# Forgetting attention: the last row tile's exponentials in other pieces, and turns that wait for the piece with their keys

## The chip, the cores and the metric

One core of one Trainium2 chip runs the whole kernel. The metric is device time in microseconds (us) from launch to end. Three runs of the kernel before gave 2520.92, 2524.76 and 2529.96 us, median 2524.76.

## The reference

The kernel computes one streaming-encoder block on 2048 frames and 16 meta tokens of width 1024: layer norm, one projection, sliding-window attention (8 heads), forgetting attention (8 heads), output projection, a mixture of 32 experts. The change lies in the forgetting attention alone:

```
for i in range(lp // Q_BLOCK):                      # 128 queries at a time
    lo, hi = i * Q_BLOCK, (i + 1) * Q_BLOCK
    s = einsum('bqhd,bkhd->bhqk', q[:, lo:hi], k[:, :hi]) * (HEAD_DIM ** -0.5)
    s = s + cum[:, :, lo:hi, None] - cum[:, :, None, :hi]
    mask = (idx[None, :hi] <= idx[lo:hi, None]) & key_valid[None, :hi]
    p = softmax(where(mask, s, -inf), axis=-1)
    outs.append(einsum('bhqk,bkhd->bqhd', p, v[:, :hi]))
```

So query tile i (0 to 15) sees 16 meta keys and 128 (i + 1) others, 2064 for the last one.

## The kernel before

The program is a row of phases on one core. `phase_forget` works through 32 units (h, g): head h, and group g of four query tiles 4g to 4g+3, called j = 0 to 3 below. A head is four units, g = 0, 1, 2, 3, which have 5, 9, 13 and 17 blocks of keys (first the 16 meta keys, `b == TILES`, then 128 keys each).

Two streams are interleaved. For the unit ahead, n + 1:
- PE `scores` (L1474, L1475, mask L1477) fills one of three banks of `ps_r` with one row chunk of up to 512 keys.
- DVE `maxima` (L1404) adds the cumulative bias, writes the row into `s` and keeps its maximum; `tops` (L1412) takes the maximum of the tile.
- ACT `exponential` (L1343) runs exp in place over a piece of the row and sums it into `part`. `row_pieces(i)` gives the pieces: one up to 1040 keys (i up to 7), else two halves.

For the unit now, n, and each of its blocks k:
- PE `turn` (L1490) transposes up to four 128-wide squares of `s`, one for each j, into one of four banks `ps_t`. It first waits until `p_lo` of block k - 4 is done. At a unit's first block it waits, before the square of each j, for all pieces of tile j.
- ACT `probabilities_high` (L1350) makes `p_hi`, DVE `probabilities_low` (L1417) makes `p_lo`.
- PE `values` (L1501, L1502) multiplies the block four behind the turned one. For a unit's first block it also waits for `oT_out`: ACT's `copy_output` (L1356) must have emptied `ps_o` of the unit before. `turn_back` (L1509) follows, then DVE `divide` (L1430).

During g = 1 and g = 2 the next head's keys, queries and values are split into high and low parts: ACT `split_high` (k L1324, q L1329, v L1334), DVE `split_low` (k L1381, q L1385, v L1389).

Nothing is scheduled at run time. `steps()` gives every step a place between 0 and 1 within the unit, sorts by it, and each engine issues its own share of this one list in that order. The rule for exponentials spreads the pieces of a tile over a short stretch behind its last row chunk:

```
events += [(rate * (done + 0.8) + 0.14 * SPREAD * (i + 0.5) / len(mine), "exp", r)
           for i, r in enumerate(mine)]
```

Blocks are at (i + 0.5) / count, splits at (i + 0.5) / count of those of their unit.

Of the kernel before, what the change touches and what calls it, by code (L numbers as in the profile page):

```python
# [19 lines left out]
P = 128  # L20
# [3 lines left out]
META = 16  # L24
TOK = SEQ + META
TILES = SEQ // P
# [32 lines left out]
def wait(engine, sem, value):  # L59

    if isinstance(value, int) and value <= 0:
        return
    engine.wait_ge(sem, value)
# [1046 lines left out]
def row_pieces(i):  # L1110

    keys = P * (i + 1) + META
    half = keys // 2 // P * P
    return [(0, keys)] if keys <= 8 * P + META else [(0, half), (half, keys - half)]


def phase_forget(nc, sems, ident, t):
# [16 lines left out]
    with ExitStack() as ctx:  # L1134
        m = Space(nc, ctx, "fox", sems)
        GROUPS4 = TILES // 4
# [11 lines left out]
        rows_before, pieces_before, blocks_before = [0], [0], [0]  # L1148
        for n, (h, g) in enumerate(units):
            rows += [(n, j, c, key, width) for j in range(4) for c, (key, width) in enumerate(row_chunks(4 * g + j))]  # L1150
            pieces += [(n, j, c, key, width) for j in range(4) for c, (key, width) in enumerate(row_pieces(4 * g + j))]
            blocks.append((n, TILES, META, 0))
            blocks += [(n, b, P, P * max(0, b - 4 * g)) for b in range(4 * g + 4)]
            rows_before.append(len(rows))
            pieces_before.append(len(pieces))
            blocks_before.append(len(blocks))
        copy_at = {blocks_before[n + 1] + LAG: n for n in range(UNITS - 1)}
        back_at = {blocks_before[n + 1] + LAG + 1: n for n in range(UNITS - 1)}
        row_at = [[sum(P * (4 * g + i + 1) + META for i in range(j)) for j in range(5)] for g in range(GROUPS4)]
# [13 lines left out]
        s = [m.sb(f"s{i}", [P, row_at[GROUPS4 - 2 + i][4]]) for i in range(2)]  # L1173
        mx = [m.sb(f"mx{g}", [P, 4, g + 2]) for g in range(GROUPS4)]
        ntop = m.sb("ntop", [P, 2, 4])
        part = [m.sb(f"part{g}", [P, 4, 2]) for g in range(GROUPS4)]
        total = m.sb("total", [P, 2, 4])
        inv = m.sb("inv", [P, 2, 4])
        p_hi = m.sb("p_hi", [P, P_SLOTS, SBT], F32R)
# [25 lines left out]
        probs = m.sem("probs")  # L1205
# [17 lines left out]
        def steps():  # L1223

            SPREAD = 0.7
            for n in range(-1, UNITS):
                events = []
                if n + 1 < UNITS:  # L1230
                    g = units[n + 1][1]
                    ahead = range(rows_before[n + 1], rows_before[n + 2])
                    rate = SPREAD / len(ahead)
                    events += [(rate * (i + 0.5), "scores", r) for i, r in enumerate(ahead)]
                    for j in range(4):
                        done = sum(len(row_chunks(4 * g + i)) for i in range(j + 1))
                        events.append((rate * (done + 0.4), "tops", 4 * (n + 1) + j))
                        mine = [r for r in range(pieces_before[n + 1], pieces_before[n + 2]) if pieces[r][1] == j]
                        events += [(rate * (done + 0.8) + 0.14 * SPREAD * (i + 0.5) / len(mine), "exp", r)
                                   for i, r in enumerate(mine)]  # L1240
                if n < 0:
                    events += [(0.5 + 0.01 * i, "split", (0, what, which)) for i, (what, which) in enumerate(SPLITS)
                               if (what, which) not in (("k", 0), ("q", 0))]
                if n >= 0:
                    now = range(blocks_before[n], blocks_before[n + 1])
                    events += [((i + 0.5) / len(now), "block", k) for i, k in enumerate(now)]
                    head, g = units[n]
                    if g in (1, 2) and head + 1 < B_HEADS:
                        mine = SPLITS[4 * (g - 1):4 + 6 * (g - 1)]
                        events += [((i + 0.5) / len(mine), "split", (head + 1, *one)) for i, one in enumerate(mine)]  # L1250
                for _, what, which in sorted(events, key=lambda event: event[0]):
                    yield what, which
# [202 lines left out]
        @block.tensor  # L1455
        def _(pe):
            def score_bank(use):
                place = ring_of[use]
                if place >= R_BANKS:
                    what, which = ring[place - R_BANKS]  # L1460
                    pe.wait_ge(biased if what == "row" else o_ready, which + 1)
                return ps_r[place % R_BANKS]

            def scores(r):
                n, j, c, key, width = rows[r]
                h, g = units[n]
                i, u = 4 * g + j, h % 2
                if j == 0 and c == 0:
                    pe.wait_ge(k_split, PIECES * h + g + 1)
                    pe.wait_ge(q_split, PIECES * h + g + 1)  # L1470
                bank = score_bank(("row", r))
                out, queries, keys = bank[:, 0:width], slice(i * P, (i + 1) * P), slice(key, key + width)
                last = key + width == P * (i + 1) + META
                nc.tensor.matmul(out, q_two[:, u, queries], k_hi[:, u, keys], start=True, stop=False)  # L1474
                done = nc.tensor.matmul(out, q_two[:, u, queries], k_lo[:, u, keys], start=False, stop=not last)  # L1475
                if last:
                    done = nc.tensor.matmul(bank[:, width - P:width], ident_r[:], future_r[:],  # L1477
                                            start=False, stop=True)
                done.then_inc(rows_done, 1)

            def turn(k):
                n, b, keys, skip = blocks[k]
                g = units[n][1]
                wait(pe, p_split, k + 1 - T_BANKS)
                out = ps_t[k % T_BANKS]
                for j in range(skip // P, 4):
                    if b == TILES:
                        pe.wait_ge(probs, pieces_before[n] + sum(len(row_pieces(4 * g + i)) for i in range(j + 1)))
                    at = row_at[g][j] + (0 if b == TILES else META + b * P)
                    done = nc.tensor.transpose(out[0:keys, j * P:(j + 1) * P], s[g % 2][:, at:at + keys], ident[:])  # L1490
                done.then_inc(p_turned, 1)

            def values(k):
                n, b, keys, skip = blocks[k]
                h, g = units[n]
                u, slot, out = h % 2, k % P_SLOTS, ps_o[:, skip:SBT]
                if b == TILES:
                    pe.wait_ge(v_split, 2 * (h + 1))
                    wait(pe, oT_out, n)
                pe.wait_ge(p_split, k + 1)  # L1500
                nc.tensor.matmul(out, v_two[0:keys, u, b], p_hi[0:keys, slot, skip:SBT], start=b == TILES, stop=False)  # L1501
                nc.tensor.matmul(out, v_two[0:keys, u, b], p_lo[0:keys, slot, skip:SBT], start=False, stop=b == 4 * g + 3  # L1502
                                 ).then_inc(pv_done, 1)

            def turn_back(n):
                pe.wait_ge(oT_out, n + 1)
                bank = score_bank(("back", n))
                for j in range(4):
                    done = nc.tensor.matmul(bank[:, j * P:j * P + HD], oT[:, n % 2, j * P:(j + 1) * P], pair_sum[:],  # L1509
                                            start=True, stop=True)  # L1510
                done.then_inc(o_turned, 1)

            pe.wait_ge(masks_ready, 2)
            pe.wait_ge(cleared, GROUPS4 + 1)
            for what, which in steps():
                if what == "block":
                    turn(which)
                    for k in (which - LAG - 1, which - LAG):
                        held = k > 0 and blocks[k][1] == TILES
                        if k >= 0 and held == (k < which - LAG):  # L1520
                            values(k)
                    if which in back_at:
                        turn_back(back_at[which])
                elif what == "scores":
                    scores(which)
            for k in range(len(blocks) - LAG, len(blocks)):
                values(k)
            turn_back(UNITS - 1)
# [1004 lines left out]
def hybrid_block_kernel(nc, t):  # L2533

    with ExitStack() as ctx:
# [6 lines left out]
        with ExitStack() as early:  # L2542
# [3 lines left out]
            phase_project(nc, ctx, ident, t, gates)  # L2546
            phase_window(nc, ctx, ident, t, gates)
        phase_forget(nc, ctx, ident, t)
        keep = Space(nc, ctx, "keep", ctx)
        logits = keep.sb("logits", [P, TILES, N_GROUPS + N_EXPERTS])  # L2550
# [37 lines left out]
```

## Time and profile before

| what | value |
|---|---|
| median of three runs | 2524.76 us |
| the profiled execution's own time | 2522.01 us |
| its span, first to last instruction | 2519.9 us |
| mean granted TensorE clock | 0.94 of full speed |
| PE, DVE, ACT busy over the span | 87%, 67%, 60% |
| forgetting attention | from 717 to 1283 us of the span |
| PE, DVE, ACT busy in it | 509.6, 461.6, 402.0 of 566 us |

The pattern of one head repeats every 68 to 70 us. A row of the timeline gives the start, the length, engine, line, operation, output and inputs; in brackets stands how long the engine was idle before it, and what ended that.

### The profile page before, as it was taken

Reading aid. Unit: us, or ns where it says so; the run is one execution under the profiler, and the core shown is the slowest. Engines: PE = TensorE matmul, PEld = TensorE weight load, DVE = VectorE, ACT = ScalarE, POOL = GpSimd, SP = SyncE. Lnnn points to the kernel's source line nnn. Section 1 sums busy time; section 2 is a strip of 40 time slices with the busy share of each in tenths; the row PEclk is TensorE's granted clock in tenths of the full one; section 3 lists DMA queues with packets and bytes.
Section 4 is the critical chain, followed back from the end, with each engine's and each line's share of the span. In section 5 each row is a group of like instructions: output and inputs, shape, how many; then the busy total and the mean of one; then the engine's idle time right before and its main releaser. Section 6 shows DMA issues by size and latency. Waiting matters only on the chain. (4 is left out here: it accounts for less than half of the span.)

```text
span 2519.9 us, 35973 instructions
## 1 busy us (share of the span) xinstructions
PE 2200.0 (87%) x11294; PEld 1783.4 (71%) x11294; DVE 1700.5 (67%) x3112; ACT 1504.0 (60%) x2389; POOL 331.3 (13%) x436
## 2 busy tenths in 40 slices
PE   7999899758859999999979995599999999999970
PEld 6778788635547777777858884487888888888860
DVE  5323231166658888888843333889999999999976
ACT  4323241266646777776743432477888888788866
POOL 0111111100000000000000000112222222222211
PEclk9999999979979999999989997799999999999995
DMA  6425352252252222211043331799878779999837
GB/s 196 174 100 157 121 180 84 75 133 77 68 129 66 66 68 68 68 39 36 9 149 134 145 137 59 255 368 322 270 239 274 251 250 316 326 313 300 272 93 283
DMA packets 210506, 420.06 MB, mean 167 GB/s; under 512 B 36264, under 2 KB 86776, under 8 KB 209496
## 3 DMA queue, kind: packets, MB, share of 16 engines
q1 hardware_dynamic: 177352, 314.15, 36.6%
q0 software_dynamic: 32016, 103.26, 14.2%
q10 hardware_dynamic: 1032, 1.31, 0.4%
q8 instruction: 57, 0.93, 0.2%
q14 instruction: 49, 0.40, 0.1%
HBM read 437.12 MB, written 86.39 MB: 208 GB/s over the span
## 5 line engine op out<-in xcount | busy, mean ns | idle before, releaser
L2343 DVE TENSOR_TENSOR moe_w_lo<-fetch_w_raw,moe_w_hi 128x1024 fp32r<-128x1024 f32 x376 | 435.4, 1218 | 12.1 <-ACT moe_w_hi L2272 11.9
L2272 ACT ACTIVATE moe_w_hi<-fetch_w_raw 128x1024 fp32r<-128x1024 f32 x376 | 369.1, 1053 | 75.7 <-DMA fetch_w_raw<-in_w_e_up_dram 39.2
L2397 PE MATMUL moe_ps_gu<-moe_w_hi,moe_xT_hi 128*128 128x512 f32 x736 | 293.2, 398 | 4.5 <-DVE moe_xT_lo L2354 4.5
L2399 PE MATMUL moe_ps_gu<-moe_w_hi,moe_xT_lo 128*128 128x512 f32 x736 | 288.9, 393 | 0.0
L2398 PE MATMUL moe_ps_gu<-moe_w_lo,moe_xT_hi 128*128 128x512 f32 x736 | 288.5, 392 | 0.0
L1350 ACT ACTIVATE fox_p_hi<-fox_ps_t 128x512 fp32r<-128x512 f32 (+4 forms) x352 | 181.3, 531 | 108.5 <-PE fox_ps_t L1490 107.7
L1417 DVE TENSOR_TENSOR fox_p_lo<-fox_ps_t,fox_p_hi 128x512 fp32r<-128x512 f32 (+4 forms) x352 | 211.0, 611 | 28.8 <-ACT fox_p_hi L1350 27.3
L1490 PE MATMUL fox_ps_t<-ident,fox_s 128*128 128x128 f32 (+1 forms) x1216 | 200.0, 279 | 29.6 <-ACT fox_s L1343 18.7
L2349 DVE TENSOR_TENSOR moe_d_lo<-fetch_d_raw,moe_d_hi 128x1024 fp32r<-128x1024 f32 x184 | 213.0, 1221 | 10.3 <-ACT moe_d_hi L2280 10.1
L1404 DVE CUSTOM_DVE_ANT_0 fox_s<-fox_ps_r,fox_ncum 128x512 f32<-128x512 f32 (+4 forms) x352 | 193.7, 569 | 21.1 <-PE fox_ps_r L1475 14.0
L1343 ACT ACTIVATE fox_s<-fox_s,fox_ntop 128x144 f32<-128x144 f32 (+5 forms) x192 | 173.4, 904 | 46.8 <-DVE fox_ntop L1412 46.4
L1490 PEld LDWEIGHTS fox_ps_t<-ident,fox_s 128*128 128x128 f32 (+1 forms) x1216 | 141.2, 137 | 75.6 <-ACT fox_s L1343 27.2
L410 ACT ACTIVATE proj_qk_out<-proj_ps_chunk 128x512 f32<-128x512 f32 x52 | 31.1, 598 | 259.7 <-PE proj_ps_chunk L624 254.2
L2280 ACT ACTIVATE moe_d_hi<-fetch_d_raw 128x1024 fp32r<-128x1024 f32 x184 | 179.4, 1058 | 0.0
L622 PE MATMUL proj_ps_chunk<-proj_hT_hi,proj_w_hi 128*128 128x512 f32 x416 | 164.5, 395 | 8.7 <-ACT proj_qk_out L410 8.3
L1474 PE MATMUL fox_ps_r<-fox_k_hi,fox_q_two 128*128 128x512 f32 (+4 forms) x352 | 140.6, 399 | 35.3 <-DVE fox_q_two L1385 14.0
L499 DVE TENSOR_TENSOR proj_w_lo<-proj_w_raw,proj_w_hi 128x2048 fp32r<-128x2048 f32 (+1 forms) x28 | 59.9, 2139 | 155.8 <-ACT proj_w_hi L402 155.8
L2397 PEld LDWEIGHTS moe_ps_gu<-moe_w_hi,moe_xT_hi 128*128 128x128 f32 x736 | 139.4, 189 | 33.6 <-DVE moe_xT_lo L2354 3.5
L624 PE MATMUL proj_ps_chunk<-proj_hT_hi,proj_w_lo 128*128 128x512 f32 x416 | 162.8, 391 | 0.0
L623 PE MATMUL proj_ps_chunk<-proj_hT_lo,proj_w_hi 128*128 128x512 f32 x416 | 162.8, 391 | 0.0
L1501 PE MATMUL fox_ps_o<-fox_p_hi,fox_v_two 128*128 128x512 f32 (+4 forms) x352 | 160.5, 456 | 1.9 <-issue 1.8
L2399 PEld LDWEIGHTS moe_ps_gu<-moe_w_hi,moe_xT_lo 128*128 128x128 f32 x736 | 139.3, 189 | 30.2
(312 smaller groups left out, 5002.9 us busy)
## 6 DMA issues: line engine op xcount, KB each, us to landing
fetch_w_raw<-in_w_e_gate_dram SPq DMA_DIRECT2D x192, 512.0 KB
fetch_w_raw<-in_w_e_up_dram SPq DMA_DIRECT2D x192, 512.0 KB
fetch_d_raw<-in_w_e_down_dram SPq DMA_DIRECT2D x92, 1024.0 KB
proj_w_raw<-in_w_in_dram SPq DMA_DIRECT2D x24, 1024.0 KB, 5.2
proj_xt<-in_x_dram SPq DMA_DIRECT2D x16, 512.0 KB
h<-proj_hrow POOLq DMA_DIRECT2D x16, 512.0 KB, 3.4
win_q_raw<-qT SPq DMA_DIRECT2D x32, 256.0 KB, 4.0
mix_o<-o SPq DMA_DIRECT2D x16, 512.0 KB, 4.4
```

The costliest lines, as they stand in the source:

```text
L1343: nc.scalar.activation(here, here, ACT.Exp, bias=ntop[:, n % 2, j:j + 1], accum_out=part[g][:, j, c:c + 1]).then_inc(probs, 1)
L1350: nc.scalar.activation(p_hi[0:keys, k % P_SLOTS, skip:SBT], ps_t[k % T_BANKS][0:keys, skip:SBT], ACT.Copy).then_inc(p_high, 1)
L1404: nc.vector.tensor_tensor_reduce(out=s[g % 2][:, at:at + width], in0=ps_r[ring_of["row", r] % R_BANKS][:, 0:width], in1=ncum[:, h % 2, key ...
L1417: nc.vector.tensor_tensor(p_lo[0:keys, k % P_SLOTS, skip:SBT], ps_t[k % T_BANKS][0:keys, skip:SBT], p_hi[0:keys, k % P_SLOTS, skip:SBT].bi ...
L1490: done = nc.tensor.transpose(out[0:keys, j * P:(j + 1) * P], s[g % 2][:, at:at + keys], ident[:])
L2272: nc.scalar.activation(w_hi[:, k], w_raw[:, k].rearrange("p j n -> p (j n)"), ACT.Copy).then_inc(gu_high, 1)
L2280: nc.scalar.activation(d_hi[:, k], d_raw[:, k], ACT.Copy).then_inc(dn_high, 1)
L2343: nc.vector.tensor_tensor(w_lo[:, k], w_raw[:, k].rearrange("p j n -> p (j n)"), w_hi[:, k].bitcast(F32), ALU.subtract).then_inc(gu_split, 1)
L2349: nc.vector.tensor_tensor(d_lo[:, k], d_raw[:, k], d_hi[:, k].bitcast(F32), ALU.subtract).then_inc(dn_split, 1)
L2397: nc.tensor.matmul(out, xT_hi[:, slot, k], w_hi[:, k, cols], start=k == 0, stop=False)
L2398: nc.tensor.matmul(out, xT_hi[:, slot, k], w_lo[:, k, cols], start=False, stop=False)
L2399: done = nc.tensor.matmul(out, xT_lo[:, slot, k], w_hi[:, k, cols], start=False, stop=k == KT - 1)
```

## The change

Only tile j = 3 of each unit gets other pieces. In keys:

| unit | tile i | pieces before | pieces now |
|---|---|---|---|
| g = 0 | 3 | 528 | 528 |
| g = 1 | 7 | 1040 | 528, 512 |
| g = 2 | 11 | 768, 784 | 528, 1024 |
| g = 3 | 15 | 1024, 1040 | 528, 768, 768 |

A turn of the first block waits for all pieces of tiles 0 to 2 as before, but of tile 3 only for the piece with the meta keys. The turn of block b = 4 (its first key is 528), and in g = 3 also of b = 10 (key 1296), waits for the piece that begins there.

```diff
     keys = P * (i + 1) + META
     half = keys // 2 // P * P
-    return [(0, keys)] if keys <= 8 * P + META else [(0, half), (half, keys - half)]
+    if i % 4 == 3:
+        cuts = [0, 4 * P + META] + ([10 * P + META] if i == 15 else []) + [keys]
+    else:
+        cuts = [0, keys] if keys <= 8 * P + META else [0, half, keys]
+    return [(at, to - at) for at, to in zip(cuts, cuts[1:]) if to > at]
...
-        part = [m.sb(f"part{g}", [P, 4, 2]) for g in range(GROUPS4)]
+        part = [m.sb(f"part{g}", [P, 4, 3]) for g in range(GROUPS4)]
...
                 for j in range(skip // P, 4):
-                    if b == TILES:
-                        pe.wait_ge(probs, pieces_before[n] + sum(len(row_pieces(4 * g + i)) for i in range(j + 1)))
-                    at = row_at[g][j] + (0 if b == TILES else META + b * P)
+                    key = 0 if b == TILES else META + b * P
+                    mine = row_pieces(4 * g + j)
+                    if b == TILES or j == 3 and key in [first for first, width in mine]:
+                        before = pieces_before[n] + sum(len(row_pieces(4 * g + i)) for i in range(j))
+                        needed = len(mine) if j < 3 else sum(first <= key for first, width in mine)
+                        pe.wait_ge(probs, before + needed)
+                    at = row_at[g][j] + key
                     done = nc.tensor.transpose(out[0:keys, j * P:(j + 1) * P], s[g % 2][:, at:at + keys], ident[:])
```

On PE, DVE, POOL and SP every instruction stays in its place. On ACT there are 16 exponentials more (208 for 192), and since the places of pieces depend on their number, the order moves in g = 2. Lines of the changed kernel are 4 higher on ACT (L1343 is L1347 there).

ACT at the end of unit g = 2 of head 1, before (`fox_s` is the exponential, `fox_p_hi` the high part of a turned block, `fox_k_hi` and `fox_q_two` the splits of the next head's keys and queries):

```order
L1350 ACTIVATE fox_p_hi<-fox_ps_t 128x512 x2
L1324 ACTIVATE fox_k_hi<-fox_k_raw 128x512
L1343 ACTIVATE fox_s,fox_part<-fox_s,fox_ntop 128x1024
L1343 ACTIVATE fox_s,fox_part<-fox_s,fox_ntop 128x1040
L1350 ACTIVATE fox_p_hi<-fox_ps_t 128x384
L1350 ACTIVATE fox_p_hi<-fox_ps_t 128x256
L1329 ACTIVATE fox_q_two<-fox_q_raw 128x512
L1350 ACTIVATE fox_p_hi<-fox_ps_t 128x128
```

The same place on ACT now:

```order
L1354 ACTIVATE fox_p_hi<-fox_ps_t 128x512 x2
L1347 ACTIVATE fox_s,fox_part<-fox_s,fox_ntop 128x528
L1328 ACTIVATE fox_k_hi<-fox_k_raw 128x512
L1347 ACTIVATE fox_s,fox_part<-fox_s,fox_ntop 128x768
L1354 ACTIVATE fox_p_hi<-fox_ps_t 128x384
L1347 ACTIVATE fox_s,fox_part<-fox_s,fox_ntop 128x768
L1354 ACTIVATE fox_p_hi<-fox_ps_t 128x256
L1333 ACTIVATE fox_q_two<-fox_q_raw 128x512
L1354 ACTIVATE fox_p_hi<-fox_ps_t 128x128
```

The key split has moved from ahead of the tile's exponentials to behind the first of them, and the third exponential lies between two blocks' high parts.

ACT at the end of unit g = 0 of head 2, before:

```order
L1350 ACTIVATE fox_p_hi<-fox_ps_t 128x256
L1343 ACTIVATE fox_s,fox_part<-fox_s,fox_ntop 128x1040
L1356 ACTIVATE fox_oT<-fox_ps_o 128x512
L1350 ACTIVATE fox_p_hi<-fox_ps_t 128x128
L1350 ACTIVATE fox_p_hi<-fox_ps_t 16x512
```

The same place on ACT now:

```order
L1354 ACTIVATE fox_p_hi<-fox_ps_t 128x256
L1347 ACTIVATE fox_s,fox_part<-fox_s,fox_ntop 128x528
L1347 ACTIVATE fox_s,fox_part<-fox_s,fox_ntop 128x512
L1360 ACTIVATE fox_oT<-fox_ps_o 128x512
L1354 ACTIVATE fox_p_hi<-fox_ps_t 128x128
L1354 ACTIVATE fox_p_hi<-fox_ps_t 16x512
```

Both new pieces stand ahead of the output copy `fox_oT`, where one stood. At the end of g = 1 the two exponentials (768 and 784, now 528 and 1024) keep their places.

## Rows read from the trace of the kernel before

**Rows 1.** Windows view, 100 us of the forgetting attention: window, length, engines' busy time, PEclk.

```profile
900.00:1000.00 100.00, 91.93 (x544) 72.88 (x543) 84.22 (x245) 72.79 (x152) 4.51 (x6) 0.97 0.29 72
```

**Rows 2.** Waits view, 717 to 1290 us: us in total, times, longest.

```profile
PE fox_ps_t L1490 <- ACT fox_s L1343: 18.7, 16, 2.4
```

**Rows 3.** Timeline, end of g = 0 in head 4: start, length, engine, operation.

```profile
1014.41 0.49 PE L1490 MATMUL fox_ps_t<-ident,fox_s 128*16 128x128 f32 x3
1015.00 1.16 ACT L1343 ACTIVATE fox_s<-fox_s,fox_ntop 128x1040 f32<-128x1040 f32 x1 [1.01 <-DVE fox_ntop L1412]
1016.16 0.58 ACT L1356 ACTIVATE fox_oT<-fox_ps_o 128x512 f32<-128x512 f32 x1
1016.30 0.28 PE L1490 MATMUL fox_ps_t<-ident,fox_s 128*16 128x128 f32 x1 [1.41 <-ACT fox_s L1343]
1016.83 0.46 PE L1501 MATMUL fox_ps_o<-fox_p_hi,fox_v_two 16*128 16x512 f32 x1 [0.25 <-issue]
```

**Rows 4.** Lines view by form, 717 to 1290 us: count, busy us, mean ns.

```profile
L1343 ACT ACTIVATE fox_s<-fox_s,fox_ntop 128x768 f32<-128x768 f32 x16 | 15.0, 938 | 7.9 <-DVE fox_ntop L1412 7.9
...
L1343 ACT ACTIVATE fox_s<-fox_s,fox_ntop 128x528 f32<-128x528 f32 x8 | 5.8, 728 | 1.5 <-DVE fox_ntop L1412 1.5
L1343 ACT ACTIVATE fox_s<-fox_s,fox_ntop 128x512 f32<-128x512 f32 x8 | 5.8, 722 | 2.8 <-DVE fox_ntop L1412 2.8
```

**Rows 5.** Timeline, end of g = 1 in head 4.

```profile
1032.23 0.94 ACT L1343 ACTIVATE fox_s<-fox_s,fox_ntop 128x768 f32<-128x768 f32 x1 [0.74 <-DVE fox_ntop L1412]
...
1034.24 0.28 PE L1490 MATMUL fox_ps_t<-ident,fox_s 128*16 128x128 f32 x1 [0.76 <-ACT fox_s L1343]
...
1034.36 0.67 ACT L1334 ACTIVATE fox_v_two<-fox_v_raw 128x576 fp32r<-128x576 f32 x1
...
1035.07 0.76 DVE L1389 TENSOR_TENSOR fox_v_two<-fox_v_raw,fox_v_two 128x576 fp32r<-128x576 f32 x1 [1.81 <-ACT fox_v_two L1334]
...
1036.08 0.68 DVE L1404 CUSTOM_DVE_ANT_0 fox_s<-fox_ps_r,fox_ncum 128x512 f32<-128x512 f32 x1
...
1036.82 0.19 PEld L1474 LDWEIGHTS fox_ps_r<-fox_k_hi,fox_q_two 128*128 128x128 f32 x1 [0.44 <-DVE fox_mx L1404]
```

**Rows 6.** Timeline, end of g = 2 in head 4.

```profile
1054.02 0.63 ACT L1324 ACTIVATE fox_k_hi<-fox_k_raw 128x512 fp32r<-128x512 f32 x1
...
1054.99 1.15 ACT L1343 ACTIVATE fox_s<-fox_s,fox_ntop 128x1024 f32<-128x1024 f32 x1 [0.35 <-DVE fox_ntop L1412]
...
1055.47 0.68 DVE L1381 TENSOR_TENSOR fox_k_lo<-fox_k_raw,fox_k_hi 128x512 fp32r<-128x512 f32 x1
...
1056.07 0.68 DVE L1417 TENSOR_TENSOR fox_p_lo<-fox_ps_t,fox_p_hi 128x512 fp32r<-128x512 f32 x1
1056.14 1.15 ACT L1343 ACTIVATE fox_s<-fox_s,fox_ntop 128x1040 f32<-128x1040 f32 x1
...
1056.81 0.90 PE L1490 MATMUL fox_ps_t<-ident,fox_s 128*16 128x128 f32 x4 [0.40 <-DVE fox_p_lo L1417]
...
1057.29 0.74 ACT L1350 ACTIVATE fox_p_hi<-fox_ps_t 128x384 fp32r<-128x384 f32 x2
...
1057.92 0.62 ACT L1329 ACTIVATE fox_q_two<-fox_q_raw 128x512 fp32r<-128x512 f32 x1
...
1058.58 0.69 DVE L1385 TENSOR_TENSOR fox_q_two<-fox_q_raw,fox_q_two 64x512 fp32r<-64x512 f32 x1 [0.23 <-ACT fox_q_two L1329]
...
1059.78 0.66 PE L1490 MATMUL fox_ps_t<-ident,fox_s 128*128 128x128 f32 x4 [0.36 <-DVE fox_p_lo L1417]
```

**Rows 7.** Timeline, an unhindered first turn of a unit (g = 0, head 4).

```profile
1007.62 0.60 PE L1490 MATMUL fox_ps_t<-ident,fox_s 128*16 128x128 f32 x4
```

**Rows 8.** Windows view, unit g = 1 in heads 1, 2 and 4 (columns as in Rows 1).

```profile
804.79:825.96 21.17, 19.03 (x97) 15.49 (x96) 15.71 (x52) 13.46 (x28) 1.50 (x2) 0.84 0.06 13
875.16:894.80 19.64, 17.40 (x98) 14.12 (x97) 15.65 (x52) 13.46 (x28) 1.50 (x2) 0.91 0.06 14
...
1014.41:1033.00 18.59, 15.92 (x98) 12.68 (x96) 15.56 (x52) 13.35 (x28) 1.50 (x2) 1.00 0.06 15
```

## The prediction

> **What bounds the kernel now.** I read the windows view first: in the forgetting attention PE is busy 91.93 of 100 us, DVE 84.22, ACT 72.79 [rows 1]. PE sets the pace, so only what moves PE's instructions counts. The waits view then says for what PE stands still: 18.7 us for the exponentials (L1343), 16 times [rows 2]. The timeline puts these at the first turn of a unit, at three of the four boundaries of each head. The four boundaries look the same to 0.02 us in heads 1 to 6, so I work them out in head 4 and multiply.
>
> At g0→g1, three squares are turned at once, the fourth is held 1.41 us until the 1040-wide exponential is done. The next thing on PE, the values of a 16-key block, starts at 1016.83, not because of the turn: it needs ACT's output copy (1016.16 to 1016.74), which is queued behind the exponential [rows 3]. At g1→g2 PE waits 0.76 us for the pieces 768 and 784 [rows 5]. At g2→g3 it first waits 0.40 us for DVE's `p_lo`; the four squares then take 0.90 us where unhindered ones take 0.60, so 0.30 is the exponential's [rows 6, 7].
>
> **What the change costs and gives.** Nothing moves on PE or DVE. What is waited for comes from ACT, in its new order.
>
> *g0→g1.* The first piece (528 wide, 0.73 us [rows 4]) starts at 1015.00 as the old one did, since it waits for the same maximum. It ends 0.43 us sooner than the 1040-wide one of 1.16 us, and the fourth square goes 0.43 sooner. But the second piece (0.72) also stands ahead of the output copy: 0.73 + 0.72 - 1.16 = 0.29 us later for the copy, and so for the values behind it [rows 3, 4]. PE works straight on from there (head 4 shows no wait again until 1025 us), so the unit ends 0.29 later. Seven times (heads 1 to 7): +2.0 us. In head 0 there is no unit before and no copy to wait for: -0.43.
>
> *g1→g2.* The first piece now ends at 1032.96, before PE gets there: the 0.76 us of wait goes. What is late next? 0.73 + 1.15 = 1.88 us of exponentials end as late as 0.94 + 0.93 did. Behind them ACT splits the values at 1034.36; DVE waits 1.81 us for that and starts at 1035.07; its next `maxima` run from 1036.08; and PE's scores at 1036.82 wait for just this bank [rows 5]. None of it moves. PE arrives there 0.76 sooner and waits 0.76 longer: 0 in seven heads. The bounds are 0 and -0.76 each; I take 0, since the row names the releaser. Head 7 splits nothing: -0.2.
>
> *g2→g3.* Here the key split has slipped behind the first exponential, which can't start before 1054.99. The split used to start at 1054.02, now at 1054.99 + 0.73 = 1055.72, ending at 1056.35. DVE's low part of the keys, in its queue at 1055.47, goes to 1056.39, 0.92 later. Behind it stands the `p_lo` which releases PE's turn at 1056.81: that moves to 1057.73 [rows 6]. So PE gains 0.30 and loses 0.92 there, 0.6 net. There is a second gate. The query split started at 1057.92, 2.93 us after 1054.99. Now there are three exponentials, the key split and the same two high parts before it: 0.73 + 0.52 + 0.93 + 0.93 + 0.63 = 3.74 us, 0.81 more (0.63 from 1057.29 to 1057.92; the split counts 0.52, as the next instruction starts about 0.1 before such a copy ends). DVE's low part of the queries (1058.58), the `p_lo` behind it and PE's turn at 1059.78 follow it, +0.81 [rows 4, 6]. The later gate decides. Bounds: -0.3, if both splits had slack that I don't see, and +0.92. I take +0.81, seven times (heads 0 to 6): +5.7. Head 7 has no splits; there the first block's high part comes sooner: -0.4.
>
> The third piece is done long before block 10. Eight more numbers in DVE's sum over `part` are hidden in its wait for PE. The second and third waits of the turns find their pieces ready: 0.
>
> Sum: +2.0 - 0.4 - 0.2 + 5.7 - 0.4 = +6.7 us.
>
> **The clock.** Behind the gap at g0→g1 (1.41 + 0.25 us without PE work) the granted clock falls to 1.2 GHz in six of the seven later heads. Unit g = 1 then takes 21.17 us at a mean of 0.84, or 19.64 at 0.91, against 18.59 in head 4 at 1.00 [rows 3, 8]: 2.6, 1.05 or 0 us. Four heads pay the full price, two the small one. The gap now holds 1.95 us of idle time in two parts. If heads 2, 4 and 7 paid in full, it would cost 1.5 + 2.6 + 1.5 = 5.6 us more; if one more head escaped, 2.6 less. I take +1.5, the middle of these: the gap grows, but it is luck where it falls. The Trainium skill ("TensorE: Matmul & The Clock Gate", section "A second HAM failure mode: psum-queue depth-cycling") says that short idle times between groups of matmuls are enough to make the clock swing. The trace agrees for this gap and not for g1→g2, after which the clock stays at 2.4 GHz.
>
> The profiled execution's own time is 2522.01 us, 2.75 below the median. By the sum it becomes 2522.0 + 6.7 + 1.5 = 2530.2, and the median 2524.76 + 8.2 = **2533 us**. A difference under 0.3% (7.6 us) can't be told from none.
>
> **The rivals.**
>
> *1. The waits on exponentials simply go (faster).* If nothing else gated PE, it would gain 8 x 0.43 + 7 x 0.76 + 8 x 0.30 = 11.2 us: 2513.6. For it speaks that PE is the busiest engine and that these waits are real. It decides whether, within 3 us after a freed turn, PE meets something queued behind the exponentials on ACT. The rows name such a thing at each boundary [rows 3, 5, 6]. Chance 0.07.
>
> *2. The new gap at g2→g3 also drops the clock (slower still).* The wait before the first turn grows from 0.40 to 1.31 us, the one before the third from 0.36 to about 0.56 (the turn between slips by 0.6). That is 1.9 us of idle time in 4 us. For it: 1.66 us is enough at g0→g1. Against: here it is less dense, and 0.76 us plus some smaller waits at g1→g2 never sufficed. If five of seven heads fall, at (2.6 + 1.05) / 2 = 1.8 us each, that is +9 on the sum: 2542. The Trainium skill's rule named above points this way. Chance 0.3.
>
> *3. The delays are taken up.* If the slip at g2→g3 were hidden by slack that PE has later, there would remain 2.0 - 0.4 - 0.2 + 0.3: about 2526.5. Against it: all three engines leave that boundary by way of the same gate, and PE has next to no idle time in g = 3. Chance 0.11.
>
> *4. The change doesn't take the wait away.* At g0→g1 this is partly so and is in the sum: the first piece still waits for the maximum, and 1.41 us shrinks only to 0.98. Elsewhere the wait is on a piece that is ready. No chance of its own.
>
> **How the numbers follow.** The sum has 0.52, with its own range 2528 to 2537 (the clock term's ends and the medians' scatter); rival 2 has 0.30, rival 3 0.11, rival 1 0.07. Slower by over 0.3% means above 2532.3: a little over half of the sum's case (0.28) and nearly all of rival 2 (0.29), 0.57. Within 0.3%: 0.24 + 0.01 + 0.10 = 0.35. Faster: rival 1 and a little more, 0.08. The range 2526 to 2543 leaves out rival 1, half of rival 3 at its lower end, and the upper tail of rival 2.
>
> **What would show it.** In the changed kernel's profile:
> - PE's wait on exponentials falls from 18.7 to about 8 us, nearly all of it at g0→g1; 208 exponentials.
> - At g0→g1 the output copy starts 1.45 us after the first exponential, not 1.16, and the 16-key values right behind it.
> - At g1→g2 the wait on L1343 is gone, and PE's gap before the scores that wait on `maxima` is near 0.9 us. Unit lengths there are the same.
> - At g2→g3 DVE waits about 0.9 us for the key split in heads 0 to 6, and PE's wait on `p_lo` before the first turn is 1.3 us, not 0.40.
> - The phase is 6 to 9 us longer, most of it at g2→g3; the clock view tells the rest.
>
> It is wrong if g1→g2 gives back its 0.76 us, if DVE doesn't wait for the key split, or if stretches at 1.2 GHz appear in g = 3 or vanish in g = 1.

## The result, and the profile after

The changed kernel takes 2534.76 us (median of six runs, 2532.32 to 2540.11); the kernel before 2525.10 (six runs, 2520.92 to 2529.96). The ratio is 1.0042, 95% interval 1.0027 to 1.0056: the change costs 9.7 us. The profiled execution took 2532.32 us, 10.3 more than the one before, with 208 exponentials for 192 and a mean granted clock of 0.94 in both. The forecast was 2533 us within 2526 to 2543.

The waits view of the changed kernel, forgetting attention only (engine, output and line, what it waited for; us in total, times, longest):

```profile
PE fox_ps_r L1478 <- DVE fox_mx L1408: 20.1, 35, 1.1
PE fox_ps_t L1498 <- DVE fox_p_lo L1421: 17.5, 21, 1.3
...
PE fox_ps_t L1498 <- ACT fox_s L1347: 10.0, 9, 2.4
```

The same view of the kernel before:

```profile
PE fox_ps_r L1474 <- DVE fox_mx L1404: 12.7, 28, 1.0
...
PE fox_ps_t L1490 <- DVE fox_p_lo L1417: 9.1, 22, 0.5
```

PE's wait for exponentials has fallen from 18.7 us [rows 2] to 10.0. The waits for DVE have grown by more: that for `p_lo` by 8.4 us, that for `maxima` by 7.4. The change removes or shortens the waits that it names and the time comes back elsewhere.

Where, the timeline tells. I measure each unit from PE's first turn in it to the first turn of the next; such a length takes in the waits behind its start. From the first turn of all to that of the last unit it is 532.46 us before and 542.74 after, +10.3. (What comes before it is 1.1 us longer, what comes behind it 0.7 shorter; the span goes from 2519.9 to 2530.6.)

| unit | before, us | after, us | sum over the heads |
|---|---|---|---|
| g = 0, head 0 | 11.10 | 11.00 | -0.1 |
| g = 0, heads 1 to 7 | 6.79 | 6.80 | 0 |
| g = 1, head 0 | 16.35 | 15.94 | -0.4 |
| g = 1, heads 1 to 7 | 21.17, 19.64, 21.19, 18.59, 21.06, 21.16, 18.98 | 21.43, 21.51, 21.49, 21.51, 21.41, 20.40, 19.33 | +5.3 |
| g = 2, heads 0 to 6 | 23.81 | 24.73 | +6.4 |
| g = 2, head 7 | 18.72 | 18.62 | -0.1 |
| g = 3, heads 0 to 6 | 18.62 | 18.50 | -0.8 |

**g0→g1.** Timeline of the changed kernel, head 4, the place of [rows 3]:

```profile
1020.67 0.49 PE L1498 MATMUL fox_ps_t<-ident,fox_s 128*16 128x128 f32 x3
1021.25 0.73 ACT L1347 ACTIVATE fox_s<-fox_s,fox_ntop 128x528 f32<-128x528 f32 x1 [1.01 <-DVE fox_ntop L1416]
1021.99 0.71 ACT L1347 ACTIVATE fox_s<-fox_s,fox_ntop 128x512 f32<-128x512 f32 x1
1022.13 0.28 PE L1498 MATMUL fox_ps_t<-ident,fox_s 128*16 128x128 f32 x1 [0.98 <-ACT fox_s L1347]
1022.69 0.57 ACT L1360 ACTIVATE fox_oT<-fox_ps_o 128x512 f32<-128x512 f32 x1
1023.36 0.47 PE L1509 MATMUL fox_ps_o<-fox_p_hi,fox_v_two 16*128 16x512 f32 x1 [0.95 <-issue]
```

The fourth square waits 0.98 us and not 1.41. But the output copy starts 1.44 us after the first exponential, where it was 1.16, and PE's values 2.69 us after the first squares, where they were 2.42. Note the releaser "issue" at 0.95 us: the row doesn't name ACT's copy, though the values start 0.10 us after its end. The copy's own input was there already: in experiments 2 and 3 below the copy runs ahead of the exponentials. The Trainium skill ("TensorE: Matmul & The Clock Gate", section "Architectural detail: the array is 16× 32×32, not 1× 128×128") calls ACT's queue strictly first in, first out; these rows agree: a copy that could run earlier stands 1.44 us behind two exponentials.

**g1→g2**, the place of [rows 5]:

```profile
1041.40 0.74 ACT L1347 ACTIVATE fox_s<-fox_s,fox_ntop 128x528 f32<-128x528 f32 x1 [0.73 <-DVE fox_ntop L1416]
...
1042.14 1.14 ACT L1347 ACTIVATE fox_s<-fox_s,fox_ntop 128x1024 f32<-128x1024 f32 x1
1042.18 0.60 PE L1498 MATMUL fox_ps_t<-ident,fox_s 128*16 128x128 f32 x4
...
1044.24 0.76 DVE L1393 TENSOR_TENSOR fox_v_two<-fox_v_raw,fox_v_two 128x576 fp32r<-128x576 f32 x1 [1.81 <-ACT fox_v_two L1338]
...
1045.99 0.34 PE L1478 MATMUL fox_ps_r<-fox_k_hi,fox_q_two 128*128 128x144 f32 x1 [1.03 <-DVE fox_mx L1408]
```

The first turn no longer waits. DVE still waits 1.81 us for the split values, and the scores behind that start 3.81 us after the turn, where it was 3.82: the 0.76 us are waited away in front of them.

**g2→g3**, the place of [rows 6]:

```profile
1064.17 0.74 ACT L1347 ACTIVATE fox_s<-fox_s,fox_ntop 128x528 f32<-128x528 f32 x1 [0.87 <-DVE fox_ntop L1416]
...
1064.90 0.61 ACT L1328 ACTIVATE fox_k_hi<-fox_k_raw 128x512 fp32r<-128x512 f32 x1
...
1065.55 0.69 DVE L1385 TENSOR_TENSOR fox_k_lo<-fox_k_raw,fox_k_hi 128x512 fp32r<-128x512 f32 x1 [0.82 <-ACT fox_k_hi L1328]
...
1066.90 0.60 PE L1498 MATMUL fox_ps_t<-ident,fox_s 128*16 128x128 f32 x4 [1.31 <-DVE fox_p_lo L1421]
...
1068.55 0.69 DVE L1389 TENSOR_TENSOR fox_q_two<-fox_q_raw,fox_q_two 64x512 fp32r<-64x512 f32 x1 [1.15 <-ACT fox_q_two L1333]
...
1069.75 0.66 PE L1498 MATMUL fox_ps_t<-ident,fox_s 128*128 128x128 f32 x4 [0.68 <-DVE fox_p_lo L1421]
```

DVE now waits 0.82 us for the key split, and PE's first turn 1.31 for the `p_lo` behind it. That is the +0.92 of g = 2. The turn itself takes 0.60 and not 0.90, and by the third turn 0.12 has been made up (g = 3).

**The clock.** In g = 1 there are three lengths again [rows 8]. Windows view of the changed kernel, g = 1 in heads 1 and 6 (window, length, busy time of PE, PEld, DVE, ACT, POOL, PEclk, DMA share, GB/s):

```profile
806.18:827.61 21.43, 18.94 (x97) 15.23 (x96) 15.65 (x52) 13.72 (x32) 1.50 (x2) 0.84 0.05 13
...
1163.59:1183.99 20.40, 17.46 (x97) 14.00 (x96) 15.56 (x52) 13.61 (x32) 1.50 (x2) 0.92 0.05 13
```

Before, heads 1, 3, 5 and 6 had the long stretch at 1.2 GHz, 2 and 7 a short one, 4 none. Now heads 1 to 5 have the long one, 6 and 7 a shorter one. In g = 3 the granted clock stays at 1.00. Where a head has the same form in both kernels, g = 1 is 0.26 to 0.35 us longer (heads 1, 3, 5 and 7: 21.17 to 21.43, 21.19 to 21.49, 21.06 to 21.41, 18.98 to 19.33); so 7 x 0.3 = 2.1 of the +5.3 are the copy, and 3.2 are the clock. These 3.2 us compare one execution of each kernel. How much the clock takes differs between executions too: ten of the kernel of experiment 2 took 2514.84 us at a mean granted clock of 0.944 up to 2529.65 at 0.936.

### The profile page after: what moved, and what is told of

Its sections match the earlier page's. It is cut to its first block and busy times, and to the rows that moved or that the text cites. A ratio compares the mean times of both kernels' runs of the same rounds, so it can differ in the third digit from the quotient of the medians.

```text
span 2530.6 us, 36019 instructions
## 1 busy us (share of the span) xinstructions
PE 2198.6 (87%) x11294; PEld 1785.9 (71%) x11294; DVE 1700.8 (67%) x3112; ACT 1506.5 (60%) x2421; POOL 329.6 (13%) x436
## 3 DMA queue, kind: packets, MB, share of 16 engines
q10 hardware_dynamic: 1032, 1.31, 0.4%
## 5 line engine op out<-in xcount | busy, mean ns | idle before, releaser
L1347 ACT ACTIVATE fox_s<-fox_s,fox_ntop 128x656 f32<-128x656 f32 (+8 forms) x208 | 177.9, 856 | 50.6 <-DVE fox_ntop L1416 50.5
```

The lines of the kernel that those rows point to most:

```text
L1347: nc.scalar.activation(here, here, ACT.Exp, bias=ntop[:, n % 2, j:j + 1], accum_out=part[g][:, j, c:c + 1]).then_inc(probs, 1)
```

## The experiments

All ratios are to the kernel before, run on the same chip. "After" is the changed kernel.

**1. The key split back ahead of tile 15's exponentials** (from after):

```diff
-events += [((i + 0.5) / len(mine), "split", (head + 1, *one)) for i, one in enumerate(mine)]
+events += [(0.745 if one == ("k", 3) else (i + 0.5) / len(mine), "split", (head + 1, *one))
+           for i, one in enumerate(mine)]
```

> The changed kernel with one thing put back: the next head's last key split stands again ahead of tile 15's exponentials (its place in the list 0.745 instead of 0.75). My theory (the loss at g2->g3 is mostly the split queued behind the first piece): the first turn of g = 3 comes 0.91 us sooner, so unit g = 2 measures 23.81 us from first turn to first turn instead of 24.72; the third turn comes 0.50 sooner, so g = 3 measures 18.91 instead of 18.50; -0.50 us in each of seven heads, 3.5 us in all, about 2531. The 0.29 that three exponentials take more than two stays. Rival (the extra exponentials themselves cost it, wherever the split stands): the two units together stay at 43.2 us and the time at 2534.8.

2528.52 against 2525.16 us, ratio 1.0011 (0.9997 to 1.0024). g = 2 is back at 23.81, and g = 3 takes 18.89, where it was 18.62 before: the second gate, the query split. The first gate holds the first turn of g = 3 for 0.92 us, both together cost 0.80 a head, and this edit gives 0.53 of it back (I had expected 0.50). That is 3.7 us in seven heads. The median moved by 6.2: in the profile another 2 us are g = 1 units in which the clock fell for a shorter time.

**2 and 3. The output copy ahead of tile 7's exponentials**, in after and in before. The same edit in both:

```diff
-                    if which in copy_at:
+                    if which in copy_at and units[copy_at[which]][1] != 3:
...
+                    n, j, c, key, width = pieces[which]
+                    if units[n][1] == 1 and j == 3 and c == 0 and n >= 2:
+                        copy_output(n - 2)
```

> The changed kernel with ACT's output copy of the last unit of a head moved ahead of the exponentials of tile 7 (ACT is idle there for 1.0 us and the copy's input is ready). My theory (PE's values wait for the copy, and the gap drops the clock): the 0.95 us of idle time before the 16-key values goes, 7 x 1.0 = 7 us; the gap that is left is 0.98 us, and the stretches at 1.2 GHz in g = 1 go in most heads, 5 x 2.6 + 2 x 1.05 = 15 us more; 2512 to 2516. Rival A (the clock falls for another reason than this gap): only the 7 us, 2528, with as many low stretches. Rival B (the copy isn't what the values wait for): 2535.

> The kernel before (old pieces) with only the copy moved ahead of the exponential. My theory: the values follow the last turn at once, 0.5 us sooner in seven heads, -3.5 us; one solid gap of 1.41 us stays, so the clock still falls in about five of seven heads: 2519 to 2524. The difference to the run with the new pieces and the same copy is what the pieces are worth when nothing is queued behind them. Rival (the copy alone is the whole gain): as fast as that run, within 2 us.

In after: 2522.57 against 2525.16, ratio 0.9986 (0.9970 to 1.0002), slower than the 2512 to 2516 that I had expected. In before: 2521.70, ratio 0.9985 (0.9973 to 0.9997), within what I had expected, and its clock falls in five of seven heads, as I had said. Windows view of g = 1 in heads 1, 2 and 3 of the first:

```profile
806.91:824.81 17.90, 15.92 (x97) 12.67 (x96) 15.55 (x52) 13.21 (x32) 1.50 (x2) 1.00 0.07 16
874.82:893.77 18.95, 17.39 (x97) 14.13 (x96) 15.65 (x52) 13.32 (x32) 1.50 (x2) 0.91 0.06 15
943.81:964.26 20.45, 19.00 (x98) 15.41 (x96) 15.85 (x52) 13.34 (x32) 1.50 (x2) 0.83 0.06 13
```

and the undisturbed unit of the second (head 2):

```profile
876.17:894.49 18.32, 15.92 (x97) 12.67 (x96) 15.55 (x52) 13.05 (x28) 1.50 (x2) 1.00 0.06 15
```

The three rows of the first kernel are the price list of the clock: same work, same order, 17.90 at 1.00, +1.05 and +2.55 us at the two levels of the mean. At full clock, before takes 18.59 [rows 8], before with the copy ahead about 18.3, after with the copy ahead 17.90. So the two pieces give 0.40 us a head at this boundary once the copy is out of their way; in the change as made they cost 0.3 instead. In the whole time this doesn't show: the two kernels are within 0.9 us of each other, as the rival of experiment 3 had it, since the first of them still pays the 0.80 us a head at g2→g3. In before the copy's move gives 0.28 us a head (18.59 to about 18.31), where I had expected 0.5. At full clock the copy's move gives after 0.98 us a head (18.88 to 17.90), as expected; some half of what I expected of the clock missed: behind the remaining wait of 0.98 us it still falls in five of seven heads of the first kernel (18.95, 20.45, 18.96, 18.99 and 19.42 us), though only once for the long stretch.

**4. One piece for tile 7** (from after):

```diff
-    if i % 4 == 3:
+    if i % 4 == 3 and i != 7:
```

> The changed kernel with tile 7 in one piece of 1040 again, the rest as changed. My theory: the first values after g0->g1 come 0.27 us sooner in seven heads and the fourth square 0.43 later in all eight, head 0 loses 0.4: -1.5 us, and PE waits 1.41 us again; with the luck of the clock (2.6 us a head) 2530 to 2536. Rival (pieces at g0->g1 help as they were meant to): 3 us slower, 2538.

2529.73, ratio 1.0021 (1.0008 to 1.0033). g = 1 takes 21.15 and 21.19 us again where the long stretch at 1.2 GHz is (heads 4 and 5), and 19.67 to 19.69 with the short one (heads 1, 3 and 6): within 0.05 us the values of before, so the 0.3 us a head were the second piece. g = 2 stays at 24.73. One g = 3 (head 0) took 19.10 us with a stretch at 1.2 GHz in it.

**5 and 6. The second value split later**, behind the g1→g2 boundary, in after and in before:

```diff
+if g == 2:
+    events.append((0.2, "split", (head + 1, "v", 1)))
 events += [((i + 0.5) / len(mine), "split", (head + 1, *one)) for i, one in enumerate(mine)
+           if one != ("v", 1)]
```

> The changed kernel with the second value split of the next head moved from the end of g = 1 to 0.2 of g = 2 on ACT and DVE. My theory (at g1->g2 the freed 0.76 us was given back because DVE waited 1.81 us for this split): PE's gaps before the scores (1.03 and 0.26 us) mostly go and the gain comes through, 0.8 to 1.2 us in seven heads, 6 to 8 us in all, 2527 to 2529. Rival (something else holds PE there, such as DVE's own work): no more than 0.3 us a head, 2533 to 2535.

> The kernel before with only the value split moved. My theory: PE's 0.76 us wait for the exponentials at g1->g2 stays, and only the two small gaps behind it (0.12 and 0.26 us) can go: 0 to 0.4 us in seven heads, 2522 to 2525. With the two kernels without the move this makes a square: the pieces are worth 0 at g1->g2 with the split in the way and 0.6 to 0.8 us a head without it. Rival (the split's move alone gives the gain): as much gained here as with the new pieces.

In after 2529.01, ratio 1.0017 (1.0004 to 1.0029); in before 2521.54, ratio 0.9983 (0.9968 to 0.9998). g = 2 is 0.57 us shorter in both (24.73 to 24.16, 23.81 to 23.24). My theory asked for a larger gain in after, since the freed first turn should count once the split is out of the way. It fell; the rival of experiment 6, that the move gives its gain alone, held. The timeline of the first (head 4) says why:

```profile
1038.54 0.99 ACT L1357 ACTIVATE fox_p_hi<-fox_ps_t 128x256 fp32r<-128x256 f32 x3
1038.92 0.42 DVE L1424 TENSOR_TENSOR fox_p_lo<-fox_ps_t,fox_p_hi 128x256 fp32r<-128x256 f32 x1 [1.23 <-ACT fox_p_hi L1357]
...
1039.27 0.68 DVE L1411 CUSTOM_DVE_ANT_0 fox_s<-fox_ps_r,fox_ncum 128x512 f32<-128x512 f32 x1
...
1040.82 0.50 PE L1481 MATMUL fox_ps_r<-fox_k_hi,fox_q_two 128*128 128x512 f32 x1 [0.26 <-DVE fox_mx L1411]
```

and the same instruction in the second:

```profile
1038.59 0.42 DVE L1420 TENSOR_TENSOR fox_p_lo<-fox_ps_t,fox_p_hi 128x256 fp32r<-128x256 f32 x1 [1.23 <-ACT fox_p_hi L1353]
```

With the split gone DVE waits 1.23 us, with new pieces as with old, for the high part of an ordinary block, which also stands behind both exponentials on ACT. The split was one of two things behind them, and the 1024-wide second piece is what both stand behind.

**7 and 8. The moves together**: copy first, value split later and, in after, key split first.

> The changed kernel with all three moves (key split first, copy first, value split later). My theory: the gains add: 3.5 + 7 + 7 us and the clock's 10 to 15, about 2505 (2501 to 2512), faster than both kernels; PE waits under 8 us in all for exponentials, at g0->g1 alone. Rival (DVE, 84% busy, becomes the bound and eats the sum): 2512 or more.

> The kernel before with the two moves that it can have (copy first, value split later), old pieces. My theory: 2516 to 2522; the new pieces are worth 8 to 14 us once nothing is queued behind them, where they cost 10 as changed. Rival (the moves make the gain, the pieces nothing): within 3 us of the kernel with all three moves.

In after 2510.33 against 2525.50, ratio 0.9939 (0.9917 to 0.9961), within what I had expected; in before, without any new piece, 2515.02, ratio 0.9954 (0.9939 to 0.9970). I had expected the pieces to be worth 8 to 14 us here; by the medians they are worth 4.7, more than the rival's 3 and less than the theory's 8. By unit lengths at full clock they are worth less still: 0.43 us a head in g = 1 (18.33 to 17.90) and 0.6 in head 0, against 0.29 a head that g = 3 is longer (18.60 to 18.89), some 1.7 us in all. The rest is the clock, which fell in three heads of seven in the one profile and in five in the other. Most of the gain comes from reordering what stands behind the exponentials, with or without new pieces.

**9. Experiment 5, and tile 11's second piece just before it is needed:**

```diff
-events += [(rate * (done + 0.8) + 0.14 * SPREAD * (i + 0.5) / len(mine), "exp", r)
+events += [(0.97 if g == 2 and j == 3 and i else
+            rate * (done + 0.8) + 0.14 * SPREAD * (i + 0.5) / len(mine), "exp", r)
```

> The run with the value split later, and in it the second piece of tile 11 (1024 wide) moved on ACT from right behind the first to behind the high parts of the last two blocks of g = 1. New theory of why the value split's move gave old and new pieces the same 0.57 us: DVE next waits 1.23 us for the high part 128x256, which also stands behind both exponentials; DVE then works without a break and PE's scores wait for it, so it is the summed 1.88 us of exponentials that counts, not PE's wait for them. With the 1.14 us piece out of the way the scores gate moves by 0.7 to 1.1 us: unit g = 2 from 24.16 to 23.1 to 23.5 us, 5 to 8 us in all, 2521 to 2524. Rival (DVE's own load holds PE in g = 2): 24.1 and 2529.

2525.35 against 2526.62, ratio 0.9994 (0.9982 to 1.0006). g = 2 falls from 24.16 to 23.56, 0.60 us where I had expected 0.7 to 1.1. The cause that experiments 5 and 6 left is met: DVE's idle time ahead of that block's `p_lo` goes from 13.7 us in all to 4.7 (the lines view by form of experiment 5, then of this kernel):

```profile
L1424 DVE TENSOR_TENSOR fox_p_lo<-fox_ps_t,fox_p_hi 128x256 fp32r<-128x256 f32 x32 | 13.5, 422 | 13.7 <-ACT fox_p_hi L1357 13.5
L1424 DVE TENSOR_TENSOR fox_p_lo<-fox_ps_t,fox_p_hi 128x256 fp32r<-128x256 f32 x32 | 13.5, 423 | 4.7 <-ACT fox_p_hi L1357 3.7
```

The total missed what I expected by a little: two g = 3 units, in heads 1 and 3, took 19.04 and 19.16 us instead of 18.50, with the clock lowered in them.

**10. Only that idea, for every last tile** (from after, one number for the later pieces, nothing moved by hand):

```diff
-events += [(rate * (done + 0.8) + 0.14 * SPREAD * (i + 0.5) / len(mine), "exp", r)
+events += [(0.97 if j == 3 and i else
+            rate * (done + 0.8) + 0.14 * SPREAD * (i + 0.5) / len(mine), "exp", r)
```

> The changed kernel with one number changed: in tiles 7, 11 and 15 every piece but the first is placed at 0.97 of the unit, behind the high part of its last block, instead of right behind the first piece. Key split, copy and value split stay where they are. My theory (the pieces cost because they stand ahead of work that PE needs sooner): at g0->g1 the copy comes 0.71 us sooner (g = 1 at full clock 18.2), at g1->g2 the value split and the last high parts come 1.14 sooner, at g2->g3 the query split 1.84 sooner while the key split stays 0.92 late. 1.5 to 2.5 us a head, 11 to 17 us, and some of the clock: 2512 to 2523. Rival (the key split and the number of exponentials are the cost): 2530 or more.

2507.15 against 2526.62 us, ratio 0.9926 (0.9908 to 0.9943): 19.5 us faster than before, and more than I expected; in span it is 2504.6 against 2530.6 us of the change as made. Timeline at g0→g1 of head 4, to be read beside the one of after:

```profile
1002.29 0.49 PE L1498 MATMUL fox_ps_t<-ident,fox_s 128*16 128x128 f32 x3
...
1002.88 0.73 ACT L1347 ACTIVATE fox_s<-fox_s,fox_ntop 128x528 f32<-128x528 f32 x1 [1.00 <-DVE fox_ntop L1416]
...
1003.61 0.57 ACT L1360 ACTIVATE fox_oT<-fox_ps_o 128x512 f32<-128x512 f32 x1
...
1003.76 0.28 PE L1498 MATMUL fox_ps_t<-ident,fox_s 128*16 128x128 f32 x1 [0.98 <-ACT fox_s L1347]
...
1004.25 0.72 ACT L1347 ACTIVATE fox_s<-fox_s,fox_ntop 128x512 f32<-128x512 f32 x1
1004.28 0.47 PE L1509 MATMUL fox_ps_o<-fox_p_hi,fox_v_two 16*128 16x512 f32 x1 [0.25 <-issue]
```

The copy follows the first piece, and the second piece comes behind the copy and a block's high part. The values start 1.99 us after the first squares, not 2.69. At full clock g = 1 takes 18.21, against 18.59 before. g = 2 is 23.60 and g = 3 17.60. The 26.0 us between the two spans, counted up: at the same clock 0.67 x 7 in g = 1 (18.88, which is 18.59 + 0.29, to 18.21), 1.13 x 7 in g = 2, 0.90 x 7 in g = 3, together 18.9; the other 7 us are the clock, which fell less often in this profile. Of the 19.5 us against the kernel before, unit lengths at the same clock give some 12 (0.38 x 7 and 0.5 in g = 1, 0.21 x 7 in g = 2, 1.02 x 7 in g = 3); the rest is the clock, and no run shows how much of that the new order earns.

The clock still falls behind g0→g1 in three of seven heads, and now also in two g = 3 units. Windows view, g = 3 in heads 3 and 4 (heads 4 and 6 have the longer form):

```profile
977.90:995.49 17.59, 17.59 (x120) 15.24 (x121) 14.51 (x37) 13.05 (x30) 0.75 (x1) 1.00 0.74 189
1046.64:1065.73 19.09, 19.09 (x120) 16.46 (x121) 14.79 (x37) 13.25 (x30) 0.75 (x1) 0.92 0.66 173
```

Both come behind the same wait of 1.31 us for the `p_lo` behind the key split.

**11. Experiments 7 and 10 together:**

> All three moves and the later pieces deferred. My theory: the best of these kernels, 0.5 to 1.5 us a head under the run with the three moves: 2498 to 2507. PE waits for p_lo before the first turn of g = 3 for 0.40 us, and not before the third. Rival (the critical path has moved to DVE, 84% busy): no better than 2510.

2500.47 against 2526.62, ratio 0.9894 (0.9877 to 0.9910), the fastest of all: 26 us below the kernel before. With the key split first, the first turn of g = 3 waits 0.40 us again (head 4):

```profile
1044.76 0.61 PE L1504 MATMUL fox_ps_t<-ident,fox_s 128*16 128x128 f32 x4 [0.40 <-DVE fox_p_lo L1427]
```

g = 2 is 22.65, g = 3 is 17.60 in heads 0 to 6, and none of them shows a lowered clock. Experiments 9 and 10, with the key split late, take 23.56 and 23.60 in g = 2: this is the first gate alone, 0.9 us a head. In g = 1 the clock still falls in six of seven heads: only head 1 takes 17.90 us, the others up to 21.07. That is the largest loss left in g = 1.

## Why the prediction was right and where it missed

- **What bounds.** PE's wait on exponentials was real and could be cut down (18.7 to 10.0 us; I had said about 8, which left out the 2.40 us at the very start of the phase, the same in both kernels). It gained nothing but 0.41 us in head 0, since at each boundary PE, or DVE on whose `p_lo` it waits, next met something that stands behind an exponential on ACT.
- **g0→g1, +0.29 a head.** The copy is 0.28 us later behind the first exponential, the unit 0.26 to 0.35 us longer in equal clock forms (head 1: 21.17 to 21.43). Experiment 4 takes it back, experiment 2 turns it round. Head 0: -0.41 for -0.43.
- **g1→g2, 0.** Right as a number: the scores start 3.81 us after the turn, for 3.82, and PE's gap ahead of them is 1.03 us (I had said 0.9). Right for a cause that was only half named. I had put it on the value split; experiments 5 and 6 show that with the split away the pieces still give nothing, since a block's high part is late in the same place. Experiment 9 makes that good for 0.60 us. The clause "the row names the releaser" held only for the first thing in line.
- **g2→g3, +0.81 a head.** Measured +0.92 in g = 2 and -0.12 in g = 3, +0.80. Both gates are shown one at a time: without the first, the second costs 0.27 (18.62 to 18.89, experiment 1), and with the second out of the way, the first costs 0.9 (experiment 11 beside 9 and 10).
- **Head 7, -0.6 in all.** Measured -0.1 in its g = 2, for -0.2. The -0.4 would lie in its g = 3, which I could not separate: all that comes behind its first turn, to the end of the span, is 0.7 us shorter.
- **The clock, +1.5.** This is the step that was mis-sized. I took the middle of -2.6 and +5.6; it was +3.2. Head 4, which had escaped, and head 2, which had paid the small price, now paid in full; head 6 fell back from the full to a small one. (The prediction named heads 2, 4 and 7 for its upper end; two of these three came.) It lies within the bounds, and nothing here tells which head will pay. How much of it the change causes isn't shown either: the ratio's interval puts the whole change at 6.8 to 14.1 us, which less 7.1 for the rest leaves -0.3 to +7.0 for the clock. So it is in part luck that the forecast of +8.2 came so near to the measured +9.7.
- **Rival 2, the clock falls in g = 3.** It did not in the changed kernel: none of seven heads, though the wait of 1.31 us is there as worked out. But the mechanism is real: with the same wait it showed in one head of experiment 4 and in two each of experiments 9 and 10. A chance of 0.3 for five heads of seven was the wrong shape for it; one or two heads at 0.5 to 1.5 us each is what came. The Trainium skill ("TensorE: Matmul & The Clock Gate", section "A second HAM failure mode: psum-queue depth-cycling") has the clock swing where PE has short idle times between groups of matmuls frequently enough. The trace agrees in those units and not in the seven of the changed kernel.
- **Rival 1** is excluded by all three boundaries, **rival 3** by the +0.80 that stays. (Rival 3's term +0.3 stands on no row; without it and with the -0.4 of head 7 its time is 2525.8, not 2526.5.)
- **Smaller slips.** DVE sums four more numbers over `part`, not eight (128x12 for 128x8). The phase is 10.3 us longer where 6 to 9 were named as the sign, because of the clock.

The sum without the clock was +6.7; measured 10.3 - 3.2 = 7.1.

## What to carry to other kernels

Cutting a long instruction so that a waiter is released sooner paid here only where what PE needs next was not left behind the other pieces in the same queue: place the first piece early and the rest just before its first reader, and let the queue's other work through in between. Here the same cuts cost 9.7 us with all pieces side by side and gave 19.5 us with one number changed, some 12 of them by unit lengths at the same clock. Before removing a wait, read the next three or four waits of the same engine and ask of each whether it stands behind the same instruction; and where a releaser reads "issue", look at which other engine's instruction has just ended.

## What the runs showed of the hardware

- Cutting has a price on ACT: 1040 keys take 1.15 us in one piece, 528 and 512 take 0.73 + 0.72 = 1.45, so about 0.3 us for a cut.
- After the same gap with the same work, one head pays nothing and the next up to 2.6 us. In experiment 2 the units g = 1 took 17.90, 18.95 or 20.45 us (mean clock 1.00, 0.91, 0.83), and one 19.42. A wait of 0.98 us was enough in five of seven heads there, in three in experiment 7 and in six in experiment 11; one of 1.31 us in g = 3 in none to two of seven, by kernel. On the whole, longer idle time at g0→g1 went with more falls: with 1.23 us in all (experiment 10) three heads of seven, with 1.41 (experiments 3 and 8) five, with 1.66 (before, experiments 4 and 6) six or seven, with 1.93 (after, experiments 1, 5 and 9) seven each time. What decides between the heads stays open: no run tells it. Each count is of one execution.
- What a stretch at 1.2 GHz adds to PE's busy time isn't always added to the unit: in experiment 2 the short one adds 17.39 - 15.92 = 1.47 us busy and 1.05 us of length, where PE has 2 us of idle time at full clock; in g = 3 of experiment 10, where PE has none, it adds 1.50 of both.
